# A hybrid DeltaNet and mixture-of-experts trunk on one core: the experts' down projection by seven half products, and the heads' z products in other places

### What does this kernel compute?

```python
def expert_choice_ffn(h, w_router, w_gate, w_up, w_down):
    ...
    xe = t[top_i]
    hid = jax.nn.silu(jnp.einsum('ecd,edf->ecf', xe, w_gate)) * jnp.einsum('ecd,edf->ecf', xe, w_up)
    ye = jnp.einsum('ecf,efd->ecd', hid, w_down) * top_w[..., None].astype(t.dtype)
    out = jnp.zeros_like(t).at[top_i.reshape(-1)].add(ye.reshape(-1, d))
    return out.reshape(bsz, n, d)
```

### What was edited?

The latent part of the down projection is a product of 128 tokens x 1024 by 1024 x 1024. It is cut in halves in all three dimensions and formed by Winograd's seven products of halves instead of eight. GpSimd makes four combinations of quarters of the down matrix, VectorE four of `hid`; a product of a half has 64 tokens, so two of them are written to the lower and the upper 64 partitions of PSUM, and one (`part2`) is split into 256 columns each. ScalarE moves parts, and VectorE adds the parts up before the scaling. The third combination overwrites a quarter of the down matrix, and the context product uses a sum of `hid` to make up for it. Buffers in `area` move to make room. In the heads, the z products run through one half of the tokens after the other, stand in other places between the levels, and VectorE's merges of the first level have another order.

```diff
+        HK = KT // 2
+        LOW, HIGH = slice(0, 64), slice(64, P)
+        down = [ring[:, 4096 * i:4096 * i + 4096].rearrange("p (k f) -> p k f", k=KT) for i in (4, 5)]
+        down11, down21 = down[0][:, 0:HK], down[0][:, HK:KT]
+        down12, down22 = down[1][:, 0:HK], down[1][:, HK:KT]
+        down_t1, down_t2, down_t4 = (x.rearrange("p (k f) -> p k f", k=HK) for x in (
+            chain[:].rearrange("p a b n -> p (a b n)"), area[:, 2560:4608], area[:, 11328:13376]))
+        down_t3 = down12
+        hid_sums = LM[:].rearrange("p c n -> p (c n)")
+        hid_s1, hid_s2, hid_s3, hid_s4 = (hid_sums[:, 256 * i:256 * i + 256].rearrange("p (k n) -> p k n", k=HK) for i in range(4))
+        hid_ctx = hid_sums[:, 1024:1024 + HK * CAPC].rearrange("p (k n) -> p k n", k=HK)
+        hid11, hid12 = hid[:, 0:HK, LOW], hid[:, HK:KT, LOW]
+        hid21, hid22 = hid[:, 0:HK, HIGH], hid[:, HK:KT, HIGH]
+        moved = area[LOW, 18496:18496 + BANK]
...
+        bank6_low, bank6_high = ps[LOW, 6 * BANK:7 * BANK], ps[HIGH, 6 * BANK:7 * BANK]
+        part6, part4 = ps[LOW, 7 * BANK:8 * BANK], ps[HIGH, 7 * BANK:8 * BANK]
+        part2_low, part2_high = ps[LOW, 5 * BANK:5 * BANK + QW], ps[HIGH, 5 * BANK:5 * BANK + QW]
+        part1, part5 = bank6_low, bank6_high
+        part3, part7 = bank6_low, bank6_high
...
-                    z_steps = [(k, half) for k in range(KT) for half in range(2)]
+                    z_steps = [(k, half) for half in range(2) for k in range(KT)]
...
-                        if not z_steps:
-                            last.then_inc(fill_ps, 1)
+                            if k == KT - 1:
+                                last.then_inc(fill_ps, 1)
...
-                    z_fill(4)
+                    z_fill(2)
...
-                    z_fill(2)
+                    z_fill(1)
...
                     for i, s in enumerate(LEVELS[1:6]):
+                        if i == 1:
+                            z_fill(3)
+                        if i == 2:
+                            z_fill(len(z_steps))
...
-                        if i == 0:
-                            z_fill(3)
+                        z_fill((2, 1, 0, 0, 0)[i])
...
                         if i == 0:
-                            z_fill(len(z_steps))
+                            z_fill(1)
                         elif i < 4:
-                            if i == 1:
-                                pe.wait_ge(z_out, 2)
+                            if i < 3:
+                                pe.wait_ge(z_out, i)
...
+                            if i == 1:
+                                z_fill(1)
...
-                        for half in range(2):
-                            arrived(4 + half)
-                            at = (6 + half) * BANK
-                            for k in range(KT):
-                                last = mm(ps[:, at:at + BANK], hid[:, k, 0:CAPL], slot(4 + half)[:, k, :],
-                                          start=(k == 0), stop=(k == KT - 1))
-                        last.then_inc(E["ye_ps"], 1)
+                        def products(*parts):
+                            for k in range(HK):
+                                for dst, left, right in parts:
+                                    last = mm(dst, left[:, k], right[:, k], start=(k == 0), stop=(k == HK - 1))
+                            last.then_inc(E["ye_ps"], 1)
+
+                        pe.wait_ge(sums[b]["combined"], 1)
+                        arrived(4)
+                        arrived(5)
+                        pe.wait_ge(sums[b]["hid_summed"], 1)
+                        products((part1, hid11, down11), (part5, hid_s1, down_t1))
+                        pe.wait_ge(sums[b]["combined"], 3)
+                        pe.wait_ge(sums[b]["hid_summed"], 2)
+                        products((part6, hid_s2, down_t2), (part4, hid22, down_t4))
+                        pe.wait_ge(sums[b]["combined"], 4)
+                        pe.wait_ge(sums[b]["hid_summed"], 4)
+                        pe.wait_ge(sums[b]["part_sb"], 3)
+                        products((part3, hid_s4, down22), (part7, hid_s3, down_t3))
+                        products((part2_low, hid12, down21[:, :, 0:QW]), (part2_high, hid12, down21[:, :, QW:BANK]))
+                        pe.wait_ge(sums[b]["hid_summed"], 5)
                         for k in range(KT):
                             for j in range(QUARTERS):
                                 at = QW * (j % 2)
-                                last = mm(ps[CAPC * j:CAPC * j + CAPC, 3 * BANK:3 * BANK + QW], hid[:, k, CAPL:CAP],
-                                          slot(4 + j // 2)[:, k, at:at + QW], start=(k == 0), stop=(k == KT - 1))
+                                tokens = hid_ctx[:, k - HK] if k >= HK and j >= 2 else hid[:, k, CAPL:CAP]
+                                last = mm(ps[CAPC * j:CAPC * j + CAPC, 3 * BANK:3 * BANK + QW], tokens,
+                                          down[j // 2][:, k, at:at + QW], start=(k == 0), stop=(k == KT - 1))
...
+                    def silu_z(half):
+                        act.wait_ge(fill_ps, 1 + 2 * half)
+                        f(zT[:, 512 * half:512 * half + 512], FILL[half], ACT.Silu).then_inc(z_out, 1)
...
+                        act.wait_ge(E["ye_ps"], 1)
+                        f(yeL[b][LOW, 0:BANK], part1, ACT.Copy).then_inc(sums[b]["part_sb"], 1)
+                        f(yeL[b][HIGH, BANK:D], part5, ACT.Copy).then_inc(sums[b]["part_sb"], 1)
+                        f(moved, part5, ACT.Copy).then_inc(sums[b]["part_sb"], 1)
+                        act.wait_ge(sums[b]["lat_added"], 1)
+                        f(yeL[b][HIGH, 0:BANK], yeL[b][LOW, BANK:D], ACT.Copy).then_inc(sums[b]["part_sb"], 1)
+                        act.wait_ge(E["ye_ps"], 4)
+                        act.wait_ge(sums[b]["lat_added"], 2)
+                        f(moved[:, 0:QW], part2_high, ACT.Copy).then_inc(sums[b]["part_sb"], 1)
                         act.drain().then_inc(ep_arrive[b], 1)
...
-                        if i < 6:
+                        if 1 < i < 6:
                             for g in range(2):
                                 merge_d(i, s, g, *SETS[g])
                         for g in range(3):
                             merge_u(i, s, g, *SETS[g])
                         if i < 6:
-                            merge_d(i, s, 2, *SETS[2])
+                            for g in range(2 if i > 1 else 0, 3):
+                                merge_d(i, s, g, *SETS[g])
...
+                        dve.wait_ge(E["hid_sb"], KT)
+                        v.tensor_tensor(hid_s1, hid21, hid22, ALU.add).then_inc(sums[b]["hid_summed"], 1)
+                        dve.wait_ge(sums[b]["hid_summed"], 1)
+                        v.tensor_tensor(hid_s2, hid_s1, hid11, ALU.subtract).then_inc(sums[b]["hid_summed"], 1)
+                        dve.wait_ge(sums[b]["hid_summed"], 2)
+                        v.tensor_tensor(hid_s4, hid12, hid_s2, ALU.subtract).then_inc(sums[b]["hid_summed"], 1)
+                        v.tensor_tensor(hid_s3, hid21, hid11, ALU.subtract).then_inc(sums[b]["hid_summed"], 1)
+                        v.tensor_tensor(hid_ctx, hid[:, 0:HK, CAPL:CAP], hid[:, HK:KT, CAPL:CAP], ALU.add
+                                        ).then_inc(sums[b]["hid_summed"], 1)
                         dve.wait_ge(ep_go[1 - b]["dve"], 1)
                         dve.sem_clear(ep_go[1 - b]["dve"])
                         modulate(1 - b)
-                        dve.wait_ge(E["ye_ps"], 1)
-                        v.scalar_tensor_tensor(out=yeL[b], in0=ps[:, 6 * BANK:8 * BANK], scalar=cur[:, b, 0:1],
+                        low1, low2, high1, high2 = yeL[b][LOW, 0:BANK], yeL[b][LOW, BANK:D], yeL[b][HIGH, 0:BANK], yeL[b][HIGH, BANK:D]
+                        added, part_sb = sums[b]["lat_added"], sums[b]["part_sb"]
+                        dve.wait_ge(E["ye_ps"], 2)
+                        dve.wait_ge(part_sb, 1)
+                        v.tensor_tensor(low2, part6, low1, ALU.add).then_inc(added, 1)
+                        dve.wait_ge(part_sb, 4)
+                        v.tensor_tensor(low2, low2, moved, ALU.add).then_inc(added, 1)
+                        dve.wait_ge(E["ye_ps"], 3)
+                        dve.wait_ge(added, 2)
+                        v.tensor_tensor(low2, part3, low2, ALU.add).then_inc(added, 1)
+                        v.tensor_tensor(high1, part7, high1, ALU.add).then_inc(added, 1)
+                        dve.wait_ge(added, 4)
+                        v.tensor_tensor(high2, high2, high1, ALU.add).then_inc(added, 1)
+                        v.tensor_tensor(high1, part4, high1, ALU.add).then_inc(added, 1)
+                        dve.wait_ge(E["ye_ps"], 4)
+                        v.tensor_tensor(low1[:, 0:QW], part2_low, low1[:, 0:QW], ALU.add).then_inc(added, 1)
+                        dve.wait_ge(part_sb, 5)
```

(34 more changed lines are left out.)

### What did one profiled run look like?

How to read it: one execution, slowest core, us unless ns; L and a number is a source line. 1 busy time by engine, 2 the same in 40 slices (tenths; PEclk the granted TensorE clock), 3 DMA queues, 4 the chain that set the end, 5 groups by cost and what they waited for, 6 DMA issues and landing times. The chain is left out here.

```text
span 3758.4 us, 54535 instructions
## 1 busy us (share of the span) xinstructions
PE 3573.7 (95%) x22775; PEld 2547.5 (68%) x22775; DVE 1099.1 (29%) x2516; ACT 856.3 (23%) x1947; POOL 575.1 (15%) x444
## 2 busy tenths in 40 slices
PE   7999999999699999999979999999996999999996
PEld 3667667554478877887847567565445877887784
DVE  3546546112511111111136546541233111111112
ACT  3434434013300000000044444420231000000001
POOL 0211220001212322231221220200010110011000
PEclk8999999999799999999989999999997999999998
DMA  6220220142378877787541220201425777777775
GB/s 243 80 83 10 82 79 8 34 157 101 126 251 272 276 260 264 264 277 259 179 141 32 78 68 25 78 8 51 173 95 182 252 260 253 272 251 264 253 267 183
DMA packets 337572, 609.80 MB, mean 162 GB/s; under 512 B 14249, under 2 KB 89391, under 8 KB 336273
## 3 DMA queue, kind: packets, MB, share of 16 engines
q1 hardware_dynamic: 321696, 564.58, 42.6%
q0 software_dynamic: 15744, 43.26, 5.1%
HBM read 555.30 MB, written 53.56 MB: 162 GB/s over the span
## 5 line engine op out<-in xcount | busy, mean ns | idle before, releaser
L1109 PE MATMUL ps<-area,ring 128*128 128x160 f32 x8192 | 1125.7, 300 | 5.1 <-DMA ring<-in_w_up_dram 5.1
L1109 PEld LDWEIGHTS ps<-area,ring 128*128 128x128 f32 x8192 | 1118.4, 191 | 12.0 <-issue 12.0
L657 PE MATMUL ps<-ring 128*128 128x512 f32 (+1 forms) x1440 | 528.4, 525 | 2.0 <-POOLq L371 2.0
L1127 PE MATMUL ps<-ring,area 128*128 128x512 f32 x1024 | 447.9, 595 | 0.0
L657 PEld LDWEIGHTS ps<-ring 128*128 128x128 f32 x1440 | 272.2, 191 | 256.2 <-issue 245.4
L1399 ACT ACTIVATE area<-ps 128x160 f32<-128x160 f32 x256 | 78.0, 305 | 1523.8 <-PE ps L1109 1523.8
L1827 DVE TENSOR_TENSOR area<-ps,area 128x160 f32<-128x160 f32 x256 | 83.1, 325 | 1049.6 <-ACT area L1399 1049.6
L1127 PEld LDWEIGHTS ps<-ring,area 128*128 128x128 f32 x1024 | 191.9, 190 | 234.5 <-issue 233.7
L620 PE MATMUL ps<-cst,area 128*128 128x128 f32 x1420 | 194.5, 285 | 84.5 <-DMA area<-xnorm,curi 18.5
L1954 POOL DMA_INDIRECT xres<-area,curi x64 | 102.3, 1599 | 1126.1 <-DVE area L1833 1080.5
L1002 PE MATMUL ps<-area,ring 128*128 128x512 f32 x600 | 271.2, 601 | 2.7 <-POOLq L371 2.7
(11 more groups left out here) (299 smaller groups left out, 3610.7 us busy)
## 6 DMA issues: line engine op xcount, KB each, us to landing
ring<-in_w_gate_dram SPq DMA_DIRECT2D x64, 2048.0 KB, 7.8
ring<-in_w_up_dram SPq DMA_DIRECT2D x64, 2048.0 KB, 12.7
ring<-in_w_down_dram SPq DMA_DIRECT2D x64, 2048.0 KB, 15.5
ring<-in_w_ada_dram SPq DMA_DIRECT2D x20, 2048.0 KB, 8.0
ring<-in_w_in_dram SPq DMA_DIRECT2D x48, 512.0 KB, 5.1
area<-xres SPq DMA_DIRECT2D x40, 512.0 KB, 5.2
xres<-area SPq DMA_DIRECT2D x23, 512.0 KB, 2.6
area<-cumulated SPq DMA_DIRECT2D x8, 1280.0 KB, 5.8
```

The lines of the kernel that those rows point to most:

```text
L657: last = mm(dst[:, a:b], hw[:, j, k, :], hT[:, k, a:b], start=(k == 0), stop=(k == KT - 1))
L1109: last = mm(ps[:, at:at + CAP], slot(2 * half + i)[:, k, P * (m % 4):P * (m % 4) + P], xeT[b][:, k, :], start=(k == 0), stop=(k == KT - 1))
L1127: last = mm(ps[:, at:at + BANK], hid[:, k, 0:CAPL], slot(4 + half)[:, k, :], start=(k == 0), stop=(k == KT - 1))
```

### How long did it take before?

| what | value |
|---|---|
| time, median of 3 | 3757.92 us |
| the profiled execution | 3760.47 us, span 3758.4 us |
| granted TensorE clock, mean | 0.974 |
| TensorE (PE) busy | 3573.7 us, 95% |
| VectorE (DVE) busy | 1099.1 us, 29% |
| ScalarE (ACT) busy | 856.3 us, 23% |
| GpSimd (POOL) busy | 575.1 us, 15% |
| DMA, mean | 162 GB/s |

### What did the forecast say?

The prediction took TensorE to bound the experts, as long as the helpers keep up. Product savings of 46 us, less 6 of new waiting, plus 4 from the z products, gave 44 us less: 3714 us, range 3692 to 3750.

### Did it help?

Run time stayed within half a per cent, up by 0.33%.

The kernel became slower: 3771.25 us (median of 8 runs, 3767.47 to 3776.72) against 3758.45 us before (8 runs, 3754.11 to 3760.47). The ratio is 1.0033, with a 95% interval of 1.0023 to 1.0044. The profiled execution took 3771.45 us, with a span of 3769.5 us and a mean granted clock of 0.968.

A forecast was written before the change was run, and what follows sets the result against it.

The forecast's parts named there:

- The saving by seven half products instead of eight: Experts' latent down projection: overlapping 64-row pairs take 12.3 to 12.8 us per expert, saving 38 to 53 us over 32.
- The wait of the first pair for the first sum: Experts, before the first pair: one more VectorE sum, about 0.4 us; 0.2 us new waiting per expert, 6 in all.
- GpSimd's combinations: Experts: four combinations of 128x2048, about 4.7 us each, 19 us per expert, fit into GpSimd's idle time.
- The z products: Heads: they fill at most the 15.4 us that TensorE waits for the merges; 4 us counted.
- The strongest way to the other side: Experts: 64-row pairs don't overlap, 24.7 us per expert, kernel near 4095 us; slower by over 0.2% had chance 0.13.

### Why was the prediction wrong?

The forecast was 3714 us, 44 us less than before; 13 us more were measured. **The main cause is that GpSimd's combinations of the down matrix hold up VectorE's sums of `hid`, for which TensorE waits.** With one operand of each sum taken from PSUM (so that the sums were of other numbers), and all else as it was, the kernel took 3706.1 us instead of 3771.25: the hold costs 65 us.

- **The saving by seven half products instead of eight: right, and sized a little low.** The forecast took 64-row products to overlap in pairs, as the context's 32-row products did, 12.3 to 12.8 us for each expert instead of 14.0. Measured from start to start it is 12.17 us against 13.93, a saving of 1.76 us where 1.2 to 1.7 were forecast. The Trainium skill, "TensorEngine Tiling (Array Packing)", section "Theoretical Speedup", gives up to 2x for a dimension of at most 64; the trace agrees here, with two 64-row products in the time of one 128-row product (0.43 us for two instructions side by side, 0.44 us for one before).
- **The wait of the first pair for the first sum: the step that failed.** The forecast gave the sum 0.4 us and TensorE 0.2 us of new waiting for each expert, 6 us in all. Where GpSimd was done, that was near: 0.28 us of waiting in an expert of the second layer. In the first layer the sum took 2.9 us on average, and TensorE waited 43.9 us for it in sixteen experts. Over both layers the wait was 50.1 us, and 8.8 us without the hold: 41 of the 65 us. Most of the rest is the second sum, for which the forecast had no wait: it took up to 4.6 us, and the second pair of half products, which needs it, began late.
- **GpSimd's combinations: the sizes were right, the conclusion was not.** The forecast gave 4.7 us each (4.5 to 4.6 measured) and counted only whether they end in time for the products. They do: with the combinations cut to 8 of 512 columns, which leaves nearly all of that work out, the kernel took 3707.89 us, no less than with the sums reading PSUM. What the forecast never asked is which VectorE instructions run beside them. In the first layer GpSimd does the next layer's modulation products first, so in fifteen of the sixteen experts one of its four combinations is running and one lies ahead of it when the sums begin; in fifteen of the second layer's sixteen they have ended or are within 0.1 us of it. Filling GpSimd's idle time was not free.
- **The clock: not in the forecast, but a small part of the cost.** Without the hold the second pair of half products begins 3.48 us after the first. In ten of the fifteen held experts of the first layer, after waits of 2.7 to 3.2 us, TensorE ran a part of the first pair at a granted clock of 0.50, and the second pair began 4.9 to 5.2 us after the first. In the other five, after waits of 2.6 to 3.1 us, the clock stayed at 1.00, and the second pair still began 4.7 to 4.8 us after the first, because it waited 1.1 us for the second sum. So an estimate of what the low clock adds, from the difference between the two, is 0.1 to 0.4 us in each of the ten; with 1.7 us in one expert of the second layer that is about 5 of the 65 us. By the same estimate the second sum has about 19, 1.3 us in each of the fifteen.
- **The z products: right, but sized too low.** The forecast counted 4 of the 15.4 us of waiting for the merges. With the heads' part of the change alone the kernel took 3746.57 us, 12 us less, and 2.9 us of waiting were left.
- **The strongest way to the other side was another one.** The forecast saw the danger in pairs that don't overlap and in GpSimd being slow. It had the right engine, but thought of its speed and not of its hold on another engine.

The terms add up: 52.5 us are saved without the hold (3758.64 - 3706.10), 12 of them in the heads and 40 in the experts, where 46 - 6 were forecast; the hold takes 65 us back. That the 40 agree is in part luck: from one expert of the second layer, the products save 1.76 us and begin 0.37 us later behind the transposes, 56 and 12 us over 32 experts, so both terms were sized low and the errors cancel.

### What carries over to other kernels?

Before work is given to an idle GpSimd, list the VectorE instructions that can run at the same time and look at where their operands lie: those with both in SBUF may each last as long as a whole GpSimd instruction that reads SBUF (4.6 us here instead of 0.42), and if one of them stands on the critical path its delay is paid. Such a hold shows as a longer duration and not as idle time, so compare one instruction's durations (minimum, median, maximum) between stretches with and without GpSimd work. It was gone with an operand in PSUM (3706.1 us, with sums of other numbers; no run here took the right sums that way) and where GpSimd's work ended before the sums. Shorter GpSimd instructions soften it but cost GpSimd more time in all: with each combination made by four, TensorE waited 24.2 us for the last of them, and the kernel took 3749.17 us.

### What did the runs show of the hardware that was not expected?

- A VectorE sum of 128x256 float32 with both operands in SBUF took 0.42 us alone and up to 4.6 us beside a GpSimd instruction of 4.5 to 4.7 us. All 31 sums that were held in the changed kernel ended 0.28 to 0.29 us after the GpSimd instruction, less than a sum's own 0.42 us; with one operand in PSUM it took 0.42 us beside the same GpSimd work. The Trainium skill, "SBUF — State Buffer", section "Who interferes with whom", states this as a rule: a VectorE instruction with two SBUF inputs contends with a GpSimd instruction that reads SBUF. The same section of the Trainium skill calls the port that they share an exclusive lock. The runs agree: with GpSimd's instructions cut to a quarter, the held sums took at most 1.5 us.
- The length of a wait didn't settle alone what TensorE's clock did. In the first layer's fifteen held experts, ten waits of 2.67 to 3.16 us were followed by a stretch at a granted clock of 0.50 (1.2 GHz), and five (2.62, 2.76, 2.79, 3.09 and 3.13 us) were followed by 1.00 (2.4 GHz) throughout; in the second layer a wait of 2.10 us was followed by a mean of 0.66 over 2983 to 2988 us. With waits of at most 1.4 us at the same place, when the combinations were split, the first pairs were not stretched.
